# Sample state updates of an mLSTM layer: one fp32r product over 96 rows in place of an fp32 product over 128 rows

### What does this kernel compute?

```python
# c0 (B,H,DH,DH) float32, DH = 256; kc, vc: keys and values of the sequence's 4 tokens
decay = jnp.exp(bcum[..., -1:] - bcum + ic - m_new[..., None])
a_end = jnp.exp(bcum[..., -1] + m - m_new)
c_new = a_end[..., None, None] * c + jnp.einsum('bhs,bhsv,bhsk->bhvk', decay, vc, kc)
n_new = a_end[..., None] * n + jnp.einsum('bhs,bhsk->bhk', decay, kc)
```

### What does the change do?

Keys and decayed values of the 32 sample tokens are each kept in 96 rows of type fp32r. ACT writes the high part of the keys into row groups 0 and 1 and DVE their low part into group 2; the values have high, low, high. So one product over 96 rows sums high by high, high by low and low by high. The decay moves from the mask of `km` to the values (`vd`), and `km` is 96 rows, masked by `mask3`. The clearing of the unused rows is gone.

```diff
--- before.py
+++ after.py
@@ -213,7 +213,12 @@
         c0_ring = [put(f"c0_ring{n}", [P, HT, DH], F32, L0 + n * 2048) for n in range(STR)]
         cn_ring = [put(f"cn_ring{n}", [P, HT, DH], F32, T0 + 4352 + 5248 + n * 2048) for n in range(STR)]
         assert 4352 + 5248 + STR * 2048 <= TSIZE and 2 * D * 4 + STR * 2048 <= A
-        km = [put(f"km{n}", [P, DH], F32, T0 + n * 1024) for n in range(2)]
+        km = [put(f"km{n}", [3 * NSAM, DH], F32R, T0 + n * 1024) for n in range(2)]
+        k3 = put("k3", [3 * NSAM, D], F32R, R[4])
+        v3 = put("v3", [3 * NSAM, D], F32R, R[4] + 4096)
+        vd = put("vd", [NSAM, D], F32, R[4] + 8192)
+        mask3 = put("mask3", [3 * NSAM, NSEQ], F32, R[4] + 12288)
+        ROWS = [slice(n * NSAM, (n + 1) * NSAM) for n in range(3)]
         s_small = T0 + 4352
         Ws = put("ws", [NSAM, H, NSAM], F32, s_small)
         alpha_s = put("alpha_s", [P, H, NSAM], F32, s_small + 512)
@@ -320,7 +325,7 @@
         hsq_made, hsq_used, hstd_made = sem("hsq_made"), sem("hsq_used"), sem("hstd_made")
         head_done, dv_made, st_done = sem("head_done"), sem("dv_made"), sem("st_done")
         cout_made, cout_stored, n_used = sem("cout_made"), sem("cout_stored"), sem("n_used")
-        sam_zero = sem("sam_zero")
+        vd_made, kv_hi, kv_lo = sem("vd_made"), sem("sample_kv_hi_made"), sem("sample_kv_lo_made")
         sb_done, sam_al, sam_arg, sam_exp, sam_sw = (sem("sam_bcast_done"), sem("sam_alpha"), sem("sam_arg"),
                                                      sem("sam_exp"), sem("sam_sw"))
         c0_in = [sem(f"c0_in{n}") for n in range(STR)]
@@ -700,6 +705,7 @@
                                      start=(h == 0 and v == 0), stop=False, skip_group_check=True)
             pe.sem_inc(upd_done, 2)
             pe.wait_ge(sam_al, 1)
+            pe.wait_ge(kv_lo, 2)
 
             def state_unit(i, u):
 
@@ -716,7 +722,7 @@
                 pe.wait_ge(cn_made, i * NSEQ + (u + 1))
                 for k in range(HT):
                     mm = nc.tensor.matmul(bank(6 + u % 2)[:, k * DH:(k + 1) * DH], km[u % 2][:, k * P:(k + 1) * P],
-                                          v_sam[:, bass.ds(i * DH, DH)], start=True, stop=True)
+                                          v3[:, bass.ds(i * DH, DH)], start=True, stop=True)
                 mm.then_inc(upd_done, 1)
 
 
@@ -915,7 +921,6 @@
                 for r in range(RING):
                     weights_hi(i, AHEAD + r)
 
-            act.wait_ge(sam_zero, 1)
             for n in range(2 * NB):
                 b, q = divmod(n, 2)
                 rows = P if b < SB else NSAM
@@ -964,8 +969,13 @@
             act.wait_ge(sb_done, 1)
             nc.scalar.activation(alpha_s[:, :, :], bank(1)[:, 0:P].rearrange("p (h t) -> p h t", h=H),
                                  ACT.Copy).then_inc(sam_al, 1)
+            for rows in ROWS[0:2]:
+                nc.scalar.activation(k3[rows, :], k_sam[0:NSAM, :], ACT.Copy).then_inc(kv_hi, 1)
             act.wait_ge(sam_arg, 1)
             nc.scalar.activation(Ws[:, :, :], Ws[:, :, :], ACT.Exp, scale=-1.0).then_inc(sam_exp, 1)
+            act.wait_ge(vd_made, 1)
+            for rows in ROWS[0:3:2]:
+                nc.scalar.activation(v3[rows, :], vd[:, :], ACT.Copy).then_inc(kv_hi, 1)
 
             def step_sigmoid(i, t0, r):
                 wait_tile(i, t0 + r)
@@ -1168,8 +1178,6 @@
                 if split:
                     low(KT - 1)
 
-            link(nc.vector.memset(v_sam[:, :], 0.0))
-            nc.vector.memset(k_sam[:, :], 0.0).then_inc(sam_zero, 1)
             dve.wait_ge(consts_in, 16 * 5)
             dve.wait_ge(wg_hi_made, 1)
             nc.vector.tensor_tensor(wg_lo[:, :, :], wg_raw[:, :, :], wg_hi[:, :, :].bitcast(F32),
@@ -1314,12 +1322,18 @@
                 return ap.rearrange("p (h t) -> p h t", h=H)
 
             dve.wait_ge(sb_done, 1)
-            link(nc.vector.memset(dm[:, :, :], 0.0))
             nc.vector.tensor_tensor(dm[0:NSAM, :, :], dec_col[0:NSAM, SB, :].unsqueeze(2).broadcast_to([NSAM, H, NSEQ]),
                                     seq_mask[:, :].unsqueeze(1).broadcast_to([NSAM, H, NSEQ]), ALU.mult)
             link(nc.vector.tensor_tensor(Ws[:, :, :], heads(bank(0)[0:NSAM, P:2 * P]),
                                          a_col[0:NSAM, SB, :].unsqueeze(2).broadcast_to([NSAM, H, NSAM]), ALU.subtract))
             nc.vector.tensor_scalar(Ws[:, :, :], Ws[:, :, :], 0.0, None, ALU.max).then_inc(sam_arg, 1)
+            nc.vector.tensor_tensor(vd[:, :].rearrange("p (h d) -> p h d", h=H),
+                                    v_sam[0:NSAM, :].rearrange("p (h d) -> p h d", h=H),
+                                    dec_col[0:NSAM, SB, :].unsqueeze(2).broadcast_to([NSAM, H, DH]),
+                                    ALU.mult).then_inc(vd_made, 1)
+            for rows in ROWS:
+                ins = nc.vector.tensor_copy(mask3[rows, :], seq_mask[:, :])
+            link(ins)
             dve.wait_ge(sam_al, 1)
             link(nc.vector.tensor_tensor(
                 q_al[:, :, :].rearrange("p (h k) t -> p h k t", k=HT),
@@ -1332,12 +1346,17 @@
             link(nc.vector.tensor_tensor(Ws[:, :, :], Ws[:, :, :], sam_mask[:, :, :].rearrange("p b j -> p (b j)")
                                          .unsqueeze(1).broadcast_to([NSAM, H, NSAM]), ALU.mult))
             nc.vector.tensor_tensor(Ws[:, :, :], heads(bank(0)[0:NSAM, 0:P]), Ws[:, :, :], ALU.mult).then_inc(sam_sw, 1)
+            dve.wait_ge(kv_hi, 4)
+            nc.vector.tensor_tensor(k3[ROWS[2], :], k_sam[0:NSAM, :], k3[ROWS[0], :].bitcast(F32),
+                                    ALU.subtract).then_inc(kv_lo, 1)
+            nc.vector.tensor_tensor(v3[ROWS[1], :], vd[:, :], v3[ROWS[0], :].bitcast(F32),
+                                    ALU.subtract).then_inc(kv_lo, 1)
+            dve.wait_ge(kv_lo, 2)
             with dve.Fori(0, H) as i:
                 for u in range(NSEQ):
                     dve.wait_ge(upd_done, i * NSEQ + (u + 1))
-                    nc.vector.tensor_scalar(km[u % 2][:, :], k_sam[:, bass.ds(i * DH, DH)],
-                                            dm[:, :, :].rearrange("p h b -> p (h b)")[:, bass.ds(i * NSEQ + u, 1)],
-                                            None, ALU.mult).then_inc(km_made, 1)
+                    nc.vector.tensor_scalar(km[u % 2][:, :], k3[:, bass.ds(i * DH, DH)].bitcast(F32),
+                                            mask3[:, u:u + 1], None, ALU.mult).then_inc(km_made, 1)
                     dve.wait_ge(upd_done, i * NSEQ + (u + 3))
                     dve.wait_ge(c0_in[u % STR], i * (16 * (NSEQ // STR)) + 16 * (u // STR + 1))
                     dve.wait_ge(cn_stored[u % STR], i * (16 * (NSEQ // STR)) + 16 * (u // STR + 1))
```

### Where does the old version spend its time?

The page is one execution under the profiler, slowest core; times in us unless marked ns, Lnnn a source line. Parts: engine busy times, 40 slices in busy tenths (PEclk is TensorE's granted clock), DMA queues, the critical chain, the costliest instruction groups (busy, mean ns, idle before and its releaser), DMA issues.

```text
span 2227.7 us, 35842 instructions
## 1 busy us (share of the span) xinstructions
PE 2168.8 (97%) x13600; PEld 2106.2 (95%) x13600; DVE 1382.7 (62%) x2462; ACT 859.6 (39%) x1415; POOL 734.4 (33%) x436
## 2 busy tenths in 40 slices
PE   6999999999999989999999999999999999999996
PEld 5997689999999989999999999999999999999996
DVE  5114732243412238899998888887776776776775
ACT  4112322222223233344447777775333333333332
POOL 2431012234433423367664444433421111111110
PEclk8999989999999999999999999999999999999998
DMA  3220025532223212266679999998999888888981
GB/s 126 96 85 10 15 97 163 169 114 85 85 86 134 104 58 76 70 193 202 212 242 355 349 351 345 352 348 313 397 359 314 284 310 298 305 299 297 317 285 68
DMA packets 170990, 466.10 MB, mean 209 GB/s; under 512 B 16872, under 2 KB 78184, under 8 KB 168936
## 3 DMA queue, kind: packets, MB, share of 16 engines
q1 hardware_dynamic: 113112, 274.48, 35.5%
q0 software_dynamic: 36864, 134.23, 17.6%
q10 hardware_dynamic: 20880, 55.58, 6.7%
HBM read 397.93 MB, written 66.30 MB: 208 GB/s over the span
## 4 chain that ended last, share of the span: by engine, by line
PE 84%; DVE 12%; DMA 1%; ACT 1%; issue 1%; POOL 0%; SPq 0%; DVEq 0%; ACTq 0%; POOLq 0%
PE pair L539 30%; PE pair L829 26%; PE pair L808 15%; PE pair L787 4%; DVE pr L1530 2%; PE pair L718 1%; PE pair L710 1%; PE pair L560 1%; DVE eq L1528 1%; DVE e L1532 1%; DVE pos L1503 1%; PE pair L756 1%; PE pair L638 1%; PE pair L619 1%; DVE erow L1556 1%
## 5 line engine op out<-in xcount | busy, mean ns | idle before, releaser
L498 POOL TENSOR_TENSOR w_lo<-w_raw,w_hi 128x1024 fp32r<-128x1024 f32 x160 | 396.6, 2483 | 704.9 <-ACT w_hi L860 704.7
L1563 DVE TENSOR_TENSOR w_lo<-w_raw,w_hi 128x1024 fp32r<-128x1024 f32 x208 | 254.9, 1225 | 218.0 <-ACT w_hi L1129 149.9
L808 PE MATMUL pair<-h_hi,w_hi 128*128 128x416 f32 x1024 | 368.8, 360 | 0.2 <-POOL w_lo L498 0.2
L829 PE MATMUL pair<-p_hi,w_hi 128*128 128x416 f32 x1024 | 359.1, 351 | 2.5 <-DVE p_lo L1605 2.5
L808 PE MATMUL pair<-h_hi,w_lo 128*128 128x416 f32 x1024 | 361.0, 353 | 0.0
L829 PE MATMUL pair<-p_lo,w_hi 128*128 128x416 f32 x1024 | 359.7, 351 | 0.0
L808 PE MATMUL pair<-h_lo,w_hi 128*128 128x416 f32 x1024 | 358.2, 350 | 0.0
L829 PE MATMUL pair<-p_hi,w_lo 128*128 128x416 f32 x1024 | 357.6, 349 | 0.0
L860 ACT ACTIVATE w_hi<-w_raw 128x1024 fp32r<-128x1024 f32 x243 | 256.1, 1055 | 227.4 <-PE pair L539 175.1
L539 PE MATMUL pair<-h_hi,w_hi 128*128 128x272 f32 x1536 | 328.7, 295 | 13.0 <-DVE h_lo L1157 8.0
L510 POOL DMA_INDIRECT erow<-in_vrows,row_idx x128 | 145.4, 1136 | 511.0 <-DVE y_tok L1590 497.1
(11 more groups left out here) (280 smaller groups left out, 3077.4 us busy)
## 6 DMA issues: line engine op xcount, KB each, us to landing
w_raw<-in_wtiles SPq DMA_DIRECT2D x368, 512.0 KB
pg<-g_scratch SPq DMA_DIRECT2D x17, 1664.0 KB
a_scratch<-a_ring ACTq DMA_DIRECT2D x128, 208.0 KB
g_scratch<-g_st ACTq DMA_DIRECT2D x13, 2048.0 KB
pa<-a_scratch SPq DMA_DIRECT2D x128, 208.0 KB, 2.9
c_ring<-in_c0T SPq DMA_DIRECT2D x32, 256.0 KB, 2.7
o_cs<-cn_ring SPq DMA_DIRECT2D x32, 256.0 KB, 2.0
x_in<-in_x SPq DMA_DIRECT2D x8, 272.0 KB, 4.7
```

What stands on the lines that cost most here:

```text
L498: nc.gpsimd.tensor_tensor(w_lo[r % RING][:, :, :], w_raw[r % RING][:, :, :], w_hi[r % RING][:, :, :].bitcast(F32), ALU.subtract).then_inc( ...
L808: mm = nc.tensor.matmul(out[:, 0:ND], w[r][:, k, :], flat(x_part)[:, k, 0:ND], start=(k == 0 and w is w_hi and x_part is H_hi), stop=(k == ...
L829: mm = nc.tensor.matmul(bank(d)[:, 0:ND], w[r][:, d, :], x_part[s][:, :], start=(c == 0 and w is w_hi and x_part is P_hi), stop=(c == CHUN ...
L1563: nc.vector.tensor_tensor(w_lo[r][:, :, :], w_raw[r][:, :, :], w_hi[r][:, :, :].bitcast(F32), ALU.subtract).then_inc(lo2_made, 1)
```

### How fast was the old version?

| what | value |
| --- | --- |
| time, median of 3 | 2233.89 us (2232.6 to 2237.83) |
| profiled execution | 2229.41 us, span 2227.7 us |
| mean granted clock of TensorE | 0.986 |
| PE busy, share of the span | 2168.8 us, 97% |
| DVE busy | 1382.7 us, 62% |
| ACT busy | 859.6 us, 39% |
| GpSimd busy | 734.4 us, 33% |
| chain that ended last, PE's share | 84% |
| L718 matmul records | 128, from 310.6 to 459.1 us, 379 ns each at the median |
| L1338 (`km`) | 32, 346/349/1835 ns shortest/median/longest |

### Did it help?

New time over old: 0.991, so faster.

The kernel with the change took 2213.96 us (median of 4 runs, 2212.55 to 2216.99) against 2233.43 us for the kernel before, measured beside it: a ratio of 0.991 with a 95% interval of 0.9895 to 0.9926. The profiled execution took 2212.55 us, its span is 2210.8 us against 2227.7, 16.9 us shorter. The lines of the source have moved: L539, L710, L718 and L1338 of before are L544, L716, L724 and L1358 now. The 32 units are laced into 16 weight tiles, not eight: four tiles a head, 48 matmuls and two units each.

A forecast was written before the change was run, and what follows sets the result against it. The prediction took TensorE to bound the kernel: 23 us saved in the units less 2 us of added wait gives 21 us, so 2233.9 - 21 = 2213 us, range 2207 to 2220.

The forecast's parts named there:

- That TensorE sets the end here: Between 305 and 460 us TensorE bounds the kernel, a unit every 4.76 us; the rest, also TensorE-bound, shifts forward.
- A saving of 0.72 us a unit: In each of 32 units the product's two matmuls fall from 0.97 to 0.25 us: 23 us, all on the path.
- About 2.1 us of delay ahead of the exponential: Ahead of the exponential for `Ws`, ACT's two added copies lengthen TensorE's existing wait by about 2.1 us.
- The wait for the masked keys stays hidden: In the units, the slowest `km` build ends before the next state product wants it, with slack of 0.7 us.
- The rival: Shorter units uncover the `km` build, wider operands take longer, each unit waits over 0.7 us: about 2236 us; slower: chance 0.02.
- The sum: Whole kernel: 23 us saved less 2 us of added delay gives 21 us, from 2233.9 to 2213 us.

### Why was the prediction right?

**The outcome and its main cause.** The kernel got 0.9% faster, 2213.96 us against 2233.43 (ratio 0.9895 to 0.9926), because TensorE, which holds 84% of the chain that ended last, needs less time for the outer products of the 32 state updates. As fp32, two matmuls of 256 columns add 0.864 us to a unit (measured by issuing them twice); as fp32r they add 0.247 us. The period of a unit fell from 4.766 to 4.140 us, 20.0 us in all. With every other part of the change kept, 96 rows included, but the operands read as fp32, a unit took 4.766 us again and the kernel 2238.49 us, beside 2235.36 for the kernel before. So it is the type, not the step from 128 to 96 rows. The Trainium skill's page "FP8 and Floating Point Precision" states under "TensorE Precision Notes" that true fp32 makes four passes through the array. The trace agrees for fp32: 0.432 us is close to four times 256 columns at 2.4 GHz and one column a cycle (4 x 0.107 = 0.427 us). The gain is not fourfold, since one fp32r matmul took 0.1235 us: 3.5 times less by these runs.

**That TensorE sets the end here: right.** The prediction read this from the chain that ended last, in which nothing but TensorE stood inside the units. After the change it still shows no wait there, and the 17.2 us by which the last unit ends earlier arrive almost whole at the end (16.9 us of span). The small rest (0.3 us) is in the stages behind; one wait of TensorE there, that of the last expert products for the low part of their operand, grew from 2.5 to 3.0 us.

**A saving of 0.72 us a unit: mechanism right, size 15% too high.** The prediction took the product's whole share in the chain, 0.97 us a unit, as the price of its two matmuls, and 0.25 us as the new price. The new price was right (0.247). But the old share held about 0.11 us that no type removes (0.97 - 0.864); after the change the share is 0.34 us, with 0.09 us of the same kind. The product before it has only 4 columns and is paced by its weight loads (eight in 0.98 us), so the fixed part may be the product's first weight load, which nothing covers; no run isolates that. The term was 20.0 us and not 23.

**About 2.1 us of delay ahead of the exponential: right in size, its cause half right.** Ahead of the units TensorE waits for a small tile of weights that ScalarE (ACT) puts through an exponential; this wait grew from 2.68 to 4.69 us. The prediction named ACT's two copies alone, which took 2.12 us as forecast. With the copies moved away the wait fell only to 4.1 us; with VectorE's decayed values and masks (1.21 and 0.50 us) moved as well it fell to 2.67. Both engines had received new work on paths that meet at one point, and the prediction did not look at the second. The copies were the longer path and so gave the size.

**What it left out.** TensorE comes out of the small matmuls at a granted clock of 0.50 (1.2 GHz). The first 24 projection matmuls took 4.65 us before and 5.45 us after, since more of them ran at the low clock; no run shows why the clock rose later. Sum: 20.0 - 2.0 - 0.8 = 17.2 us, the lead at the end of the last unit.

**The wait for the masked keys stays hidden: right, with less room than said.** The prediction gave the longest build a slack of 0.7 us. That does not come out of the trace of the kernel before: the build ended at 376.28 us and its product's first weight load started at 377.27, 0.99 us later, and a unit shorter by 0.63 us leaves 0.36. So it was measured: eight of 32 builds took 2.45 to 2.47 us and were ready 0.34 to 0.36 us before they were needed. The rival, that a shorter unit would uncover this build, did not come true but is near.

**The sum.** 2213 us was forecast and 2213.96 measured. By the profiles the gain was 17 us, by the medians 19.5 us, and the interval (16.5 to 23.5 us) holds both that and the 21 us of the forecast; so the close hit is in part luck. By the trace the sum is 3.8 us too large at the end of the last unit (21 against 17.2): 3 us from the product's price and 0.8 us from the low clock. The scatter of the runs covers that.

### What carries over to other kernels?

Where fp32 matmuls sit inside a stream that TensorE bounds and the contraction is short (32 rows here), lay high and low parts of both operands in spare rows and do one fp32r product. Here 96 rows of fp32 cost what 128 cost (fewer than 96 were not tried), and a matmul of 256 columns fell from 0.432 to 0.1235 us. Price such an exchange by issuing the matmul twice and taking the difference, since its share in the chain also holds a fixed part. Put the preparation of the operands behind whatever other engines are already making TensorE wait for, on every engine that got new work: moving it on one alone gave back 0.6 of 2.0 us.

### What did the runs show of the hardware?

**A 256-column fp32r matmul costs about what one of 272 columns does.** 0.1235 us for the extra ones, against 3.01/24 = 0.125 us for their neighbours, where the columns alone would take 0.107 us at 2.4 GHz, one a cycle. At the low clock, 1.2 GHz, the columns do set the pace: in the kernel after, 14 of the neighbours took 3.18 us (308.30 to 311.48), 0.227 us each, and 272 columns at one a cycle are 0.227 us. What sets the floor at 2.4 GHz was not tested.

**The low clock lasted longer behind the longer wait.** The windows of the kernel before and of the kernel after around the start of the stage (stretch: its length; busy time of PE, PEld, DVE, ACT and POOL with instructions; then granted clock, DMA share, GB/s):

```profile
307.00:309.00 2.00, 2.00 (x12) 2.00 (x12) 0.00 (x0) 0.00 (x0) 0.00 (x0) 0.64 0.00 0
309.00:311.00 2.00, 2.00 (x18) 1.98 (x17) 0.00 (x0) 0.00 (x0) 0.00 (x0) 1.00 0.03 8
```

```profile
309.00:311.00 2.00, 2.00 (x10) 2.00 (x10) 0.00 (x0) 0.00 (x0) 0.00 (x0) 0.50 0.00 0
311.00:313.00 2.00, 2.00 (x14) 2.00 (x13) 0.00 (x0) 0.00 (x0) 0.00 (x0) 0.69 0.03 8
```

In the three kernels whose wait for `Ws` was 2.7 us the first 24 matmuls took 4.52 to 4.65 us; in the four with a wait of 4.1 to 4.7 us, 5.28 to 5.56 us. Seven profiles agree, but none shows what decides when the clock rises.

**A VectorE operation held up by GpSimd.** The masking of the keys takes 0.345 us at the median, but 2.45 us where it began 0.08 us after GpSimd's subtraction of 2.39 us (368.52 and 368.44), and it ended 0.14 us after that did. The kernel before shows the same with another start:

```profile
373.74 2.39 POOL L498 TENSOR_TENSOR w_lo<-w_raw,w_hi 128x1024 fp32r<-128x1024 f32 x1 [7.14 <-ACT w_hi L860]
...
377.27 0.73 PEld L718 LDWEIGHTS pair<-v_sam,km 128*128 128x128 f32 x4
```

Its masking began 0.72 us after the subtraction, took 1.82 us and ended 0.15 us behind it (376.28 against 376.13). With the fp32r product issued twice the masking began 0.32 us after and took 2.22 us (335.32 and 335.00); with the fp32 product issued twice some began 1.57 us after and took 0.96 us (330.15 and 328.58); both ended 0.15 us behind the subtraction. So wherever in the subtraction the masking starts, it ends just behind it. The update of the state (0.75 us), which reads one operand from PSUM (the memory of the matmul results), kept its 0.75 us in the kernel before where it stood whole inside the subtraction (373.79). The Trainium skill's page "SBUF — State Buffer", section "SBUF: two separate sides", describes a port pair that VectorE and GpSimd lock against each other for a whole instruction, on VectorE's side only for operations in a two-port mode or with two SBUF inputs. The ends of the masking and the untouched update agree with such a lock; no run here shows which of the two conditions the masking meets, and none moved GpSimd's work away.
